# Inverting 16-row diagonal blocks of the delta rule on GpSimd, by way of memory, with chunks of 128 tokens

## The edit

Chunks become whole tiles of 128 tokens: four scan steps instead of eight, each on 128 rows. The levels become three, from 16-row blocks up to 128. The inverses of the 16-row diagonal blocks come from GpSimd: the sync queue stores the diagonal blocks of M to device memory, loads them back as one block per partition (64 partitions, 256 elements each), GpSimd computes the inverse by substitution in fifteen steps of two operations, and the sync queue stores the result and its transpose and loads them back into zeroed tiles. The right-hand sides (v and k scaled by beta) move from ScalarE to GpSimd. Preparation runs two heads ahead instead of one, with a fourth buffer for the attention tiles, three for M and two for the inverse; part of the first two heads' preparation moves into the stage before. Only the second half of M's units is transposed. The diff, cut to its core:

```diff
@@ -61,8 +61,8 @@
     ("ident", 128), ("ones", 128), ("causal", 384), ("cmp_mask", 32), ("upto", 128), ("cos", 256), ("sin", 256),
     ("rot", 128), ("dup", 128), ("duprot", 128))
 DN_CONSTS, N_DN_CONSTS = layout(
-    ("le", 128), ("ge", 128), ("lt", 128), ("gt", 128), ("chunk", 128), ("half0", 128), ("half1", 128),
-    ("level", 6 * 128), ("level_t", 6 * 128))
+    ("le", 128), ("ge", 128), ("lt", 128), ("gt", 128), ("chunk", 128),
+    ("level", 3 * 128), ("level_t", 3 * 128))
 PEER_CONSTS, N_PEER_CONSTS = layout(("iota", 128))
 MISC, N_MISC = layout(("cmp_w2", 512), ("sub_keys", 256))
...
 
         PREFETCH_SLOT = window_at["mg2", GATES2_DN] % SLOTS
-        in_ring = [ring[:, (PREFETCH_SLOT + 1 + k // 3) % SLOTS, 1024 * (k % 3):1024 * (k % 3 + 1)].rearrange("p (u n) -> p u n", n=P) for k in range(7)]
-        vb = cut(R2, NU, P)
-        atts = [cut(R2 + 1024 + 512 * k, 4, P) for k in range(3)]
-        assert R2 + 2560 <= Y_AT + 1024
+        in_ring = [ring[:, (PREFETCH_SLOT + 1 + k // 3) % SLOTS, 1024 * (k % 3):1024 * (k % 3 + 1)].rearrange("p (u n) -> p u n", n=P) for k in range(9)]
+        atts = [cut(R2 + 512 * k, 4, P) for k in range(4)]
+        mbs = mb, cut(R2 + 2048, NU, P), in_ring[6]
+        lower_t = cut(R2 + 3072, 4, P)
+        assert R2 + 3584 <= Y_AT + 1024
         ktms = [cut(L_AT + 512 * k, 4, P) for k in range(2)]
         vtms = cut(Y_AT + Y_KR * 512, 4, P), misc[:, 0:512].rearrange("p (t n) -> p t n", n=P)
         ob0, ob1 = pT[:, 0, :].rearrange("p (t n) -> p t n", n=P), cut(AB_AT + 256, NT, P)
-        pbuf, kbe = in_ring[3:5]
-        mts = in_ring[5:]
+        pbuf, kbe, vb = in_ring[3:6]
+        xbs, xts = (xb, in_ring[7]), (xt, in_ring[8])
+
+
+        BLOCK, NBLK = 16, P // 16
+        m_blocks, x_blocks, xt_blocks, x_outer = (consts[0:NBLK * NU, 2 * P + 256 * k:2 * P + 256 * (k + 1)] for k in range(4))
+        diag_stored, blocks_landed, blocks_stored, diag_landed = (new_sem(n) for n in (
+            "diagonal_blocks_stored", "diagonal_blocks_landed", "inverse_blocks_stored", "inverses_landed"))
...
 
-        LV = range(1, 6)
-        INNER = range(1, 5)
+        CHUNKS = 4
+        LATENT = 2
+        LV = range(FIRST, 7)
+        INNER = range(FIRST, 6)
 
         def with_turned(l):
...
@@ -2515,10 +2552,9 @@
 
         def where(s, d):
 
-            base, r = (2, s) if s < 4 else (0, s - 4)
-            r = r if d == 0 else 3 - r
-            t = base + r // 2
-            return d * 4 + t, t, 64 * (r % 2)
+            base, r = (2, s) if s < LATENT else (0, s - LATENT)
+            t = base + (r if d == 0 else 1 - r)
+            return d * 4 + t, t
...
-            def first_inverse(self):
-                do = self.p
-                do.own()
-                if self.h:
-                    st_dl_wait(self.dve, "pe", "xt41", self.h - 1)
-                for d, m in enumerate(("level", "level_t")):
-                    do(f"l0{d}", nc.vector.tensor_tensor(half_units(xb, d), half_units(mb, d), over_tiles(dcon(m)), ALU.mult))
-                do.own()
-                do("x", nc.vector.scalar_tensor_tensor(out=xb, in0=xb, scalar=-1.0, in1=over_tiles(ident, NU), op0=ALU.mult, op1=ALU.add))
-
-            def paired(self, do, l, d):
-
-                do(f"a{l}{d}", nc.vector.tensor_tensor(half_units(atl, d), half_units(mts[self.h % 2], d), over_tiles(dcon(("level_t", "level")[d], l)), ALU.mult))
+                self.p("m", nc.vector.tensor_tensor(self.mb, self.mb, dec, ALU.mult))
+                self.p.end()
+
+            def pair(self, l, d):
+                self.l(f"a{l}{d}", nc.vector.tensor_tensor(half_units(atl, d), half_units(self.mb, d), over_tiles(dcon(("level", "level_t")[d], l - FIRST)), ALU.mult))
 
...
             def inverse(self, l, d):
-                if l in INNER:
-                    self.l.wait("pe", f"x{l}{d}")
-                    self.l(f"x{l}{d}", nc.vector.tensor_tensor(half_units(xb, d), half_units(xb, d), tiles(d), ALU.add))
-                    return
-                self.l.wait("pe", f"xt{l}{d}")
-                self.l(f"xt{l}{d}", nc.vector.tensor_tensor(half_units(xt, d), half_units(xt, d), tiles(6 + d), ALU.add))
+                self.l.wait("pe", f"x{l}{d}")
+                self.l(f"x{l}{d}", nc.vector.tensor_tensor(half_units(self.xt, d), half_units(self.xt, d), tiles(d), ALU.add))
...
-            def sides_v(self):
-                do = self.l
-                if self.h:
-                    do.wait("pe", "u", self.h - 1)
-                self.p.wait("act", "vtm")
-                do("vb", self.scaled(vb, lambda d, t: vtms[self.h % 2][:, t, :], lambda d, t: bT[:, 16 * t + 8 * d + self.h:16 * t + 8 * d + self.h + 1]))
-
-            def sides_k(self):
-                do = self.l
-                if self.h:
-                    do.wait("pe", "w", self.h - 1)
-                do("ke", self.scaled(kbe, lambda d, t: ktms[self.h % 2][:, t, :], lambda d, t: self.of_unit(beg, d, t)))
 
...
             def transposed(self):
                 self.p.wait("pe", "mt")
-                self.p("mt", nc.scalar.activation(mts[self.h % 2], two(2), ACT.Copy))
+                if self.h:
+                    self.act.wait_ge(diag_stored, M_STORES * self.h)
+                self.p("mt", nc.scalar.activation(lower_t, tiles(2), ACT.Copy))
                 self.p.end()
...
             def transposed(self):
                 do = self.p
                 do.wait("dve", "m")
-                for u in range(NU):
-                    last = nc.tensor.transpose(two(2)[:, u, :], mb[:, u, :], ident)
+                for t in range(4):
+                    last = nc.tensor.transpose(bank(2, t * P, P), mbs[self.h % 3][:, 4 + t, :], ident)
                 do("mt", last)
                 do.end()
 
-            def first_inverse(self):
-                self.p.wait("dve", "x")
-                if self.h:
-                    self.l.wait("dve", "xt51", self.h - 1)
-                for d in range(2):
-                    self.turn_inverse(0, d)
-
             def turn_inverse(self, l, d):
-                if l:
-                    self.l.wait("dve", f"x{l}{d}")
-                if l == 1 and self.h > 1:
+                self.l.wait("dve", f"x{l}{d}")
+                if l == FIRST and self.h > 1:
                     self.s.wait("act", "ot", self.h - 2)
                 for u in range(4 * d, 4 * d + 4):
-                    last = nc.tensor.transpose(two(6)[:, u, :], xb[:, u, :], ident)
+                    last = nc.tensor.transpose(two(6)[:, u, :], self.xt[:, u, :], ident)
                 self.l(f"xt{l}{d}", last)
 
             def product(self, l, d):
                 do = self.l
-                if l == 1:
-                    self.p.wait("dve", f"a1{d}")
+                do.wait("dve", f"a{l}{d}")
+                if l == FIRST:
+                    self.pe.wait_ge(diag_landed, X_LOADS * (self.h + 1))
                     if self.h:
                         do.wait("act", "u", self.h - 1)
                 else:
-                    do.wait("dve", f"a{l}{d}")
                     do.wait("dve", f"x{l - 1}{d}")
                 for u in range(4 * d, 4 * d + 4):
-                    last = nc.tensor.matmul(two(0)[:, u, :], atl[:, u, :], xb[:, u, :], start=True, stop=True)
+                    last = nc.tensor.matmul(two(0)[:, u, :], atl[:, u, :], self.xt[:, u, :], start=True, stop=True)
                 do(f"p{l}{d}", last)
 
             def inverses(self, l, d):
                 do = self.l
-                do.wait("act", f"xt{l - 1}{d}")
+                if l > FIRST:
+                    do.wait("act", f"xt{l - 1}{d}")
                 do.wait("act", f"p{l}{d}")
-                if l in INNER:
-                    for u in range(4 * d, 4 * d + 4):
-                        last = nc.tensor.matmul(two(0)[:, u, :], xt[:, u, :], pbuf[:, u, :], start=True, stop=True)
-                    do(f"x{l}{d}", last)
-                    return
                 for u in range(4 * d, 4 * d + 4):
-                    last = nc.tensor.matmul(two(6)[:, u, :], pbuf[:, u, :], xt[:, u, :], start=True, stop=True)
-                do(f"xt{l}{d}", last)
+                    last = nc.tensor.matmul(two(0)[:, u, :], self.xb[:, u, :], pbuf[:, u, :], start=True, stop=True)
+                do(f"x{l}{d}", last)
...
+        M_STORES, X_LOADS = 16 * 2 * NBLK, 16 * 2 * NBLK
+        m3, x3, xt3 = (v.rearrange("p (i j) -> p i j", j=BLOCK) for v in (m_blocks, x_blocks, xt_blocks))
+
+        def block_inverse(pool, h):
+            do = Do(pool, st_di, "pool", h)
+            pool.wait_ge(blocks_landed, 16 * (h + 1))
+            if h >= 2:
+                st_dl_wait(pool, "pe", "w", h - 2)
+            do("zb", nc.gpsimd.memset(xbs[h % 2], 0.0))
+            do("zt", nc.gpsimd.memset(xts[h % 2], 0.0))
+            if h:
+                pool.wait_ge(blocks_stored, 64 * h)
+            do("zero", nc.gpsimd.memset(x_blocks, 0.0))
+            do.own()
```

(271 more changed lines are left out.)

174 lines of the change are left out of this document (82 added, 92 removed).

## The computation

```python
m = jnp.where(strict, jnp.einsum('bhnid,bhnjd->bhnij', kb, k) * decay, 0.0)
rhs = jnp.concatenate([v * beta[..., None], kb * jnp.exp(gc)[..., None]], axis=-1)
sol = lax.linalg.triangular_solve(m + jnp.eye(CHUNK, dtype=m.dtype), rhs,
                                  left_side=True, lower=True, unit_diagonal=True)
u, w = sol[..., :dv], sol[..., dv:]
attn = jnp.where(incl, jnp.einsum('bhnid,bhnjd->bhnij', q, k) * decay, 0.0)
...
    v_new = u_i - jnp.einsum('bhck,bhkv->bhcv', w_i, state)
    o_i = (jnp.einsum('bhck,bhkv->bhcv', q_i * jnp.exp(gc_i)[..., None], state)
           + jnp.einsum('bhij,bhjv->bhiv', a_i, v_new))
    k_dec = k_i * jnp.exp(gl_i[..., None] - gc_i)[..., None]
    state = state * jnp.exp(gl_i)[..., None, None] + jnp.einsum('bhck,bhcv->bhkv', k_dec, v_new)
```

## Baseline

| what | before |
|---|---|
| time, median of 3 runs | 4138.18 us |
| lowest and highest run | 4137.3 and 4138.28 us |
| span of the profiled execution | 4136.5 us |
| TensorE busy | 4028.0 us, 97% |
| VectorE busy | 2896.8 us, 70% |
| ScalarE busy | 1978.4 us, 48% |
| GpSimd busy | 9.6 us, 20 instructions |
| DMA packets under 512 B | 12320 of 135871 |

### Profiler output for the unedited kernel

The page is one execution under the profiler, slowest core; times in us unless marked ns, Lnnn a source line. Parts: engine busy times, 40 slices in busy tenths (PEclk is TensorE's granted clock), DMA queues, the critical chain, the costliest instruction groups (busy, mean ns, idle before and its releaser), DMA issues. The chain is left out here.

```text
span 4136.5 us, 64152 instructions
## 1 busy us (share of the span) xinstructions
PE 4028.0 (97%) x26722; PEld 3655.4 (88%) x26722; DVE 2896.8 (70%) x4659; ACT 1978.4 (48%) x3149; POOL 9.6 (0%) x20
## 2 busy tenths in 40 slices
PE   8999989999999999999999999999999999999998
PEld 8999977999997888889998999888888888888887
DVE  8898653668767776467776544898767667667666
ACT  5444473443454243366654334155455555555554
POOL 0000000000000000000000000000000000000000
PEclk9999999999999999999999999999999999999999
DMA  8888634358755544220003653547544554554552
GB/s 319 321 322 319 214 125 146 116 204 301 290 184 212 195 165 134 101 72 1 1 24 136 196 179 131 185 172 308 210 189 188 228 190 186 228 192 184 227 194 102
DMA packets 135871, 764.34 MB, mean 185 GB/s; under 512 B 12320, under 2 KB 28832, under 8 KB 66208
## 3 DMA queue, kind: packets, MB, share of 16 engines
q1 hardware_dynamic: 135584, 760.26, 50.3%
HBM read 737.14 MB, written 23.07 MB: 184 GB/s over the span
## 5 line engine op out<-in xcount | busy, mean ns | idle before, releaser
L3607 PE MATMUL ps<-pieces,gact_parts 128*128 128x512 f32 x3072 | 701.8, 389 | 0.2 <-DVE gact_parts L3722 0.2
L3607 PEld LDWEIGHTS ps<-pieces,gact_parts 128*128 128x128 f32 x3072 | 574.6, 188 | 120.1 <-DVE gact_parts L3722 0.6
L3580 PE MATMUL ps<-hp_parts,pieces 128*128 128x512 f32 x1664 | 588.9, 399 | 0.0
L884 PE MATMUL ps<-x_rounded,ring_rounded 128*128 128x256 f32 x1952 | 545.5, 279 | 0.0
L3701 DVE TENSOR_TENSOR pieces<-ring,pieces 128x512 fp32r<-128x512 f32 x464 | 321.1, 692 | 262.9 <-ACT pieces L3649 261.8
L3582 PE MATMUL ps<-hp_parts,pieces 128*128 128x256 f32 x1664 | 467.3, 281 | 0.0
L3649 ACT ACTIVATE pieces<-ring 128x512 fp32r<-128x512 f32 x464 | 293.4, 632 | 351.8 <-PE ps L3582 243.4
L3649 ACT ACTIVATE pieces<-area 128x512 fp32r<-128x512 f32 x460 | 289.8, 630 | 273.1 <-PE ps L3607 190.4
L3701 DVE TENSOR_TENSOR pieces<-area,pieces 128x512 fp32r<-128x512 f32 x460 | 317.4, 690 | 134.4 <-ACT pieces L3649 126.0
L3580 PEld LDWEIGHTS ps<-hp_parts,pieces 128*128 128x128 f32 x1664 | 312.7, 188 | 77.7
L884 PEld LDWEIGHTS ps<-x_rounded,ring_rounded 128*128 128x128 f32 x1952 | 369.0, 189 | 0.0
(11 more groups left out here) (571 smaller groups left out, 9307.1 us busy)
## 6 DMA issues: line engine op xcount, KB each, us to landing
ring<-u_dram SPq DMA_DIRECT2D x128, 1024.0 KB, 5.7
area<-v_dram SPq DMA_DIRECT2D x115, 1024.0 KB, 9.0
ring<-w_mod_dram SPq DMA_DIRECT2D x96, 1024.0 KB, 7.1
ring<-w_mg_dram SPq DMA_DIRECT2D x80, 1024.0 KB, 4.9
ring<-w_z_dram SPq DMA_DIRECT2D x77, 1024.0 KB, 5.0
ring<-w_branch_dram SPq DMA_DIRECT2D x80, 512.0 KB, 4.3
ring<-w_out_dram SPq DMA_DIRECT2D x32, 1024.0 KB, 5.0
ring<-w_y_dram SPq DMA_DIRECT2D x20, 1024.0 KB, 4.9
```

The source lines that it names most:

```text
L884: return nc.tensor.matmul(out, rest, hn_rounded[:, k, :], start=False, stop=last)
L3580: both = nc.tensor.matmul(bank(s).rearrange("p (a t) -> p a t", t=T), piece[:, b, 0, k * P:(k + 1) * P], hp2[:, :, c, :], start=(j == 0 an ...
L3607: last = nc.tensor.matmul(out, gact[:, 1 - k, ga, s, t * P:(t + 1) * P], piece[:, b, va, :], start=(s == 0 and w == 0), stop=(s == GROUP - ...
```

## Measured

New time over old: 0.9945, so faster.

The kernel takes 4111.76 us after the change, median of 4 runs (4110.37 to 4123.49), against 4137.74 us before in the same sitting: a ratio of 0.9945, with a 95% interval of 0.993 to 0.9959. The change gains 26 us. The prediction had 83.

A forecast was written before the change was run, and what follows sets the result against it. The prediction took the loop through memory, 33 us per head over TensorE's 27, as the new bound. From 43 to 33 us over eight heads is 80 us: 4138 - 80 = 4058, rounded to 4055 us, between 4012 and 4120.

The forecast's parts named there:

- TensorE bounded the stage before: Head-by-head stage before the change: TensorE busy about 39.5 of each 40 us, 43 us per head, 345 us for eight heads.
- about 140 instructions would go per head: TensorE's list in the head-by-head stage: of about 362 instructions per head, about 140 go, 16 us.
- the 27 us that they leave: TensorE's floor in the head-by-head stage after the change: about 27 us per head.
- alone would save up to 125 us: Head-by-head stage: the savings on TensorE, VectorE and ScalarE, without the added loop, give up to 125 us in all.
- forecast near 22 and 23 us: Per head after the change: VectorE lands near 22 us, ScalarE near 23 after handing eight-way scalings to GpSimd.
- the loop would replace TensorE as the bound: Head-by-head stage after the change: the loop through memory, 33 us per head, exceeds TensorE's 27 and becomes the bound.
- The length of the loop: Loop through memory, once per head, its parts waiting for one another: estimated at 33 us per head.
- The substitution: GpSimd's part of the loop: thirty dependent operations of at most 64 columns, 0.3 to 0.6 us each, 9 to 18 us.
- Four trips: Memory transfers in the loop, out and in for M's blocks and the inverse: 2.6 to 4.6 us each, 10 to 18 us.
- an unknown amount: Loop through memory: what 32 transfers in 64-byte pieces on one queue add, given no size.
- counted for eight heads: Whole head-by-head stage: from 43 to 33 us per head over eight heads, 80 us saved.
- the first head's inverse hidden under the gates: Start of the head-by-head stage: the first head's inverse is hidden under the gates, so 4058 was rounded to 4055 us.

## Looking back

### Why the prediction was right in direction and wrong in size

The forecast was 4055 us, 83 us faster; the kernel became 26 us faster, at 4111.8 us. The main cause of the small gain is the loop through memory: store the diagonal blocks of M, load them one per partition, substitute, store the inverse, load it back. It takes 38 us per head, its steps run one after the other, and the largest of them, the issue of 36 small transfers by one queue (17.5 us), is the term that the forecast did not size. With the loop taken out (the identity in place of the inverse of the diagonal blocks, no transfers) the kernel took 4059.7 us, so the loop takes back 52 of 78 us. With half of the transfers left out it took 4075.7 us, with half of the substitution left out 4062.6, and with the products of the substitution computed twice 4157.5, slower than before the change.

- That TensorE bounded the stage before, at about 43 us per head, was right: 43.2 us, 42.7 of them busy.
- That about 140 instructions would go per head was right (365 became 224), and so was the 27 us that they leave: with the loop out TensorE was busy 27.0 us per head.
- That the three engines' savings "alone would save up to 125 us" took this busy time for the length of a head. With the loop out a head took 33.9 us, since TensorE now waits 6.9 us for ScalarE and VectorE (2.9 of them for eight scalings by ScalarE), and the gain was 78 us. The weave of three heads had left half a microsecond of gaps in 43 us; with 16 us less work to lay over them, waits for the other engines show. VectorE and ScalarE are not full in such a head: they were forecast near 22 and 23 us, and were busy 19.2 and 18.5.
- That the loop would replace TensorE as the bound came out, but not for the reason given. At the forecast's 33 us the loop would not have been the bound, since a head of TensorE's own list takes 33.9 us with its waits: 27 us as the length of TensorE's head and 33 as that of the loop were both too low, and that they kept their order was luck. With half of the transfers left out the loop fell to 31 us at first, and the heads then followed at TensorE's 33.9.
- The length of the loop is the step that failed: 33 us were estimated, 38 measured. The substitution was put at 9 to 18 us; it took 12.8 in one head, and 15.9 with its memsets and the turn of the result. Four trips were put at 10 to 18 us, from rows of transfers of 512 and 64 KB; the landings that the loop waits for take 1.2, 1.1 and 2.1 us, and the landing of the loaded inverse is not waited for by the loop. The issue of the transfers on one queue was called "an unknown amount"; the middles of the two other ranges add up to 27.5 us, so that the 33 left it about 5.5. It is the largest term: 36 transfers, 32 of them 0.47 us apart, 17.5 us. The terms were the right ones, but the largest was not sized: it was 12 us short, and that the trips were put some 10 us too high hid most of it.
- The difference was then counted for eight heads, with the first head's inverse hidden under the gates (the products that TensorE does in front of the stage). It is not hidden: its GpSimd part runs from 1819.1 to 1838.2 us, TensorE waits 4.1 us for it, and the first solve of u (the product with the finished inverse that ends a head's levels) starts at 1873.7 us instead of 1862.0. With the loop out it starts at 1865.7, so 8.0 of these 11.7 us are the loop's; the other 3.7 come with the rest of the change and were not traced further. Nor is the loop shortened for the last two heads, which have no later head to prepare: with the loop out they take 24.7 and 23.0 us from solve to solve, with it 28.3 and 36.0. From the first to the last solve the kernel went from 296.0 to 262.8 us, 33.2 less; 11.7 us of that were lost at the front and 4.3 won behind the last solve, which makes the 25.8 us between the two spans. Of the 57 us by which the forecast was off, 32 lie in these seven turns (at 33 us each they would be 231) and 12 at the front; the rest is the last head and rounding.

The Trainium skill's "DMA: Bandwidth & Descriptors" (Rules for kernel authors) says to merge many small transfers into one large one, since under 64 KB one pays mostly for overhead. This trace agrees: transfers of 4 and 8 KB were issued 0.47 us apart and landed after 1.4 and 1.7 us, while a 1 MB load of gate weights landed after 4.8. The same section says that spreading transfers over several issuing engines saves only issue time; no run here tried it, but issue time is 17.5 of the 38 us of this loop.

### What to carry to other kernels

When work is moved off the bounding engine into a side loop (out to memory, another engine, back), write the loop's steps in the order in which they wait for one another and size every one of them, the issue of each transfer first: 36 small transfers on one queue cost more here than the arithmetic that they served. A step that could begin earlier belongs earlier in its list: here 16 of the 36 transfers stood for 7 us or more behind others after their data was ready, though no run shows what moving them is worth. The loop's length is what counts, even if every engine in it is idle half of the time. And the new bound need not be just the busy time of the relieved engine: waits for other engines can come out, here 6.9 us of a 33.9 us head.

### What the runs showed of the hardware that was not expected

The granted clock of TensorE fell with its waits: 0.84 to 0.92 in three heads of the changed kernel, 1.00 in each head from the second to the sixth with the loop out. TensorE's timeline in the changed kernel shows it at the first products of two heads: after a wait of 5.0 us sixteen matmuls took 3.75 us, after one of 1.75 us 2.02:

```profile
1927.08 3.75 PE L2914 MATMUL ps<-area 128*128 128x128 f32 x16 [4.99 <-issue]
...
1965.91 2.02 PE L2914 MATMUL ps<-ring,area 128*128 128x128 f32 x16 [1.75 <-issue]
```

That is the lower level of 1.2 GHz against 2.4. The Trainium skill ("TensorE: Matmul & The Clock Gate", Part 1) puts it as "the default state is throttled, and activity releases the throttle", and these rows agree. In these turns the loop, not TensorE, set the pace: TensorE was busy 30 to 33 us per head instead of 27, inside a turn of about 38.

On GpSimd, single operations of the substitution now and then took more than five times as long as the same one in another head: the product of the fifteenth step took 0.21 us in one head and 1.17 in another, that of the fourteenth 0.23 and 1.09. The shortest time of each of the thirty operations, taken over the heads, sums to 8.0 us; their sums in the eight heads are 8.8 to 13.0. The trace shows what ran beside the long ones:

```profile
1950.61 0.23 POOL L3056 TENSOR_TENSOR consts<-consts 64x28 f32<-64x28 f32 x1
1950.80 1.23 DVE L2600 TENSOR_TENSOR area<-area 128x1024 f32<-128x1024 f32 x1
1950.92 1.17 POOL L3054 TENSOR_TENSOR consts<-consts 64x15 f32<-64x15 f32 x1
1951.94 0.34 DVE L2643 SCALAR_TENSOR_TENSOR area<-area,ps 128x128 f32<-128x128 f32 x1
```

The GpSimd product begins 0.12 us after a VectorE operation whose two inputs both lie in SBUF, and ends 0.06 us after it. So it is throughout: of the 240 operations of the substitution 43 took over 0.1 us more than the shortest of their kind, and every one of the 43 overlaps such a VectorE operation. None of the 174 operations that ran beside VectorE operations with an input from PSUM ("ps") alone, or beside none that reads anything, was long. The three runs that keep the substitution, or half of it, show the same, with 37, 15 and 56 long ones and no exception. The 43 add 20 us to the eight heads' loops, about 2.5 us per head. No run moved VectorE's operations, so that the one makes the other wait is read from the traces and was not tested.
